# First stage of a decoder mixer layer: squares two blocks ahead, row scaling on GpSimd, gate weights behind x

### Which function is being tuned?

```python
def rmsnorm(x, w):
    xf = x.astype(jnp.float32)
    y = xf * lax.rsqrt(jnp.mean(xf * xf, axis=-1, keepdims=True) + EPS)
    return (y * w.astype(jnp.float32)).astype(x.dtype)

mod = jax.nn.silu(c) @ ada_w + ada_b
shift, scale, gate = jnp.split(mod, 3, axis=-1)
h = rmsnorm(x, norm_pre) * (1.0 + scale[:, None]) + shift[:, None]
proj = h @ w_in
...
beta = jax.nn.sigmoid(beta_raw)
g = -jnp.exp(a_log) * jax.nn.softplus(alpha_raw + dt_bias)
...
post = rmsnorm(merged @ w_o, norm_post)
y = (x + gate[:, None] * post).astype(x.dtype)
```

### What does the change do?

ScalarE squares blocks 0 and 1 ahead of the first eviction, and the block after next behind the evictions of blocks 0 and 1, no longer a tile between two evictions. The 16 multiplies `xh` go from VectorE to GpSimd. GpSimd issues the load of `w_head[0]` behind its first block of them and `ada(4)`, `ada(5)` (the gates' weights) behind its last. The gates' products move: the first stands ahead of the matmuls `b` and `g`. VectorE does the additions of the gates alone, and GpSimd the multiplies with `gn`. VectorE does `pre` ahead of `post`.

```diff
@@ -508,12 +508,12 @@
         s_x = [sem(f"x_in{i}") for i in range(8)]; s_xs = sem("xs_in"); s_wg = sem("wg_in")
         g_ones = sem("g_ones"); g_keep = sem("g_keep"); s_gs = sem("gate_spill"); d_id = sem("d_id")
         a_silu = sem("a_silu"); p_ct = sem("p_ct"); d_ct = sem("d_ct")
-        p_mod = sem("p_mod"); d_mod = sem("d_mod"); p_gate = sem("p_gate"); d_gate = sem("d_gate")
+        p_mod = sem("p_mod"); d_mod = sem("d_mod"); p_gate = sem("p_gate"); d_gate = sem("d_gate"); g_gate = sem("g_gate")
         a_fac = sem("a_fac"); d_fac = sem("d_fac")
 
         a_xs = count("a_xs", "sq ln rstd"); d_xs = count("d_xs", "xh mul add"); p_xs = sem("p_xs")
 
-        a_x = count("a_x", "sq0 sq1 sq2 sq3 ln rstd"); d_x = count("d_x", "xh0 xh1 xh2 xh3")
+        a_x = count("a_x", "sq0 sq1 sq2 sq3 ln rstd"); g_x = count("g_x", "xh0 xh1 xh2 xh3")
         p_x = count("p_x", " ".join(f"t{k}" for k in range(8)))
         a_h = count("a_h", "ev0 ev2 ev4 ev6"); d_h = count("d_h", "ev1 ev3 ev5 ev7")
 
@@ -545,7 +545,7 @@
                 sp.dma_start(out=cbufq[:].rearrange("p a b c -> p (a b c)"), in_=cbufq_d).then_inc(s_cb, 16)
                 sp.wait_ge(s_const, 16 * 5)
                 sp.wait_ge(s_cb, 32)
-                sp.wait_ge(d_gate, 8)
+                sp.wait_ge(g_gate, 4)
                 sp.dma_start(out=gn_d, in_=gn).then_inc(s_gs, 16)
                 sp.dma_start(out=gns_d, in_=gns).then_inc(s_gs, 16)
                 sp.wait_ge(s_gs, 32)
@@ -573,12 +573,27 @@
                     g.dma_start(out=maskb[:, c * 128:(c + 1) * 128], in_=maskb_d).then_inc(s_mk[c], 16)
                 g.dma_start(out=sel24[:], in_=sel24_d).then_inc(s_mk[0], 16)
                 g.dma_start(out=mkb[:].rearrange("p t l n -> p (t l n)"), in_=mks_d).then_inc(s_mk[0], 16)
-                g.wait_ge(p_mod, 4)
-                g.dma_start(out=wts[0][:], in_=wt3(w_head[0])).then_inc(s_w[0], 16)
+                for b in range(4):
+                    g.wait_ge(a_x.sem, a_x.at(b, "rstd"))
+                    for j in range(4):
+                        i = 4 * b + j
+                        x = xt[i // 2][:, i % 2 * D:(i % 2 + 1) * D]
+                        g_x.up(g.tensor_scalar(out=x, in0=x, scalar1=rstd[:, i:i + 1], scalar2=0.0, op0=ALU.mult, op1=ALU.add), b, f"xh{j}")
+                    if b == 0:
+                        g.wait_ge(p_mod, 4)
+                        g.dma_start(out=wts[0][:], in_=wt3(w_head[0])).then_inc(s_w[0], 16)
                 ada(4)
                 ada(5)
                 for c in range(4):
                     g.wait_ge(s_mk[c], 16 if c else 48)
+                g.wait_ge(s_gn, 16)
+                for h in range(2):
+                    cs_ = slice(h * 512, (h + 1) * 512)
+                    g.wait_ge(d_gate, 2 * h + 1)
+                    g.tensor_tensor(out=gns[:, cs_], in0=gns[:, cs_], in1=gn[0:NS, cs_], op=ALU.mult).then_inc(g_gate, 1)
+                    g.wait_ge(d_gate, 2 * h + 2)
+                    g.wait_ge(g_gate, 2 * h + 1)
+                    g.tensor_tensor(out=gn[:, cs_], in0=gn[:, cs_], in1=gt[:, cs_], op=ALU.mult).then_inc(g_gate, 1)
 
             @block.scalar
             def _(act):
@@ -619,9 +634,10 @@
                 a_xs.up(act.activation(out=rstd[0:NS, 16:17], in_=ssx[0:NS, 16:17], func=AF.Ln, bias=epsc[0:NS, 0:1], scale=1.0 / D), 0, "ln")
                 act.wait_ge(a_xs.sem, a_xs.at(0, "ln"))
                 a_xs.up(act.activation(out=rstd[0:NS, 16:17], in_=rstd[0:NS, 16:17], func=AF.Exp, scale=-0.5), 0, "rstd")
-                for j in range(4):
-                    sq(0, j)
-                rstds(0)
+                for b in range(2):
+                    for j in range(4):
+                        sq(b, j)
+                    rstds(b)
                 act.wait_ge(d_mod, 6)
                 for b in range(4):
                     for j in range(4):
@@ -629,10 +645,10 @@
                         act.wait_ge(p_x.sem, p_x.at(b, f"t{k}"))
                         a_h.up(act.activation(out=hT[:, k, b * 512:(b + 1) * 512], in_=B[m % 6][:, :], func=AF.Identity,
                                               bias=modfm[:, k, 0:1], scale=a_p[:, k:k + 1]), b, f"ev{k}")
-                        if b < 3:
-                            sq(b + 1, j)
-                    if b < 3:
-                        rstds(b + 1)
+                    if b < 2:
+                        for j in range(4):
+                            sq(b + 2, j)
+                        rstds(b + 2)
                     if b:
                         for n in LATER[b - 1]:
                             soft(n)
@@ -664,6 +680,17 @@
                     for k in range(8):
                         ins = pe.matmul(out=B[6 + n % 2][0:16, 0:w], lhsT=wab[:, k, :], rhs=hT[:, k, t0:t0 + w], start=(k == 0), stop=(k == 7))
                     ins.then_inc(p_g, 1)
+
+                def gate(g):
+                    pe.wait_ge(s_ada[g % 3], 32)
+                    if g == 5:
+                        pe.wait_ge(d_gate, 2)
+                    for k in range(8):
+                        ins = pe.matmul(out=B[4][0:NS, :], lhsT=sc17[:, k, 1:17], rhs=adat[g % 3][:, k, :], start=(k == 0), stop=(k == 7))
+                    ins.then_inc(p_gate, 1)
+                    for k in range(8):
+                        ins = pe.matmul(out=B[6][:, :], lhsT=scTp[:, k, :], rhs=adat[g % 3][:, k, :], start=(k == 0), stop=(k == 7))
+                    ins.then_inc(p_gate, 1)
                 pe.wait_ge(s_id, 16)
                 pe.wait_ge(a_silu, 1)
                 for half in range(2):
@@ -691,7 +718,7 @@
                     ins = pe.transpose(out=B[6][:, k * NS:(k + 1) * NS], in_=xs[0:NS, k * 128:(k + 1) * 128], identity=ident[0:NS, 0:NS])
                 ins.then_inc(p_xs, 1)
                 for b in range(4):
-                    pe.wait_ge(d_x.sem, d_x.at(b, "xh3"))
+                    pe.wait_ge(g_x.sem, g_x.at(b, "xh3"))
                     for k in range(8):
                         m = 8 * b + k
                         if m >= 6:
@@ -716,20 +743,12 @@
                 for c in range(16):
                     ins = pe.transpose(out=(B[0], B[1])[c // 8][:, :].bitcast(BF16)[0:24, c % 8 * 128:(c % 8 + 1) * 128], in_=stk[:, c, :], identity=identb[:])
                 p_gt.up(ins, 0, "rows")
+                gate(4)
                 pe.wait_ge(s_const, 16 * 5)
                 pe.wait_ge(d_g.sem, d_g.at(0, "tb"))
                 p_gt.up(pe.matmul(out=B[2][:, 0:128], lhsT=pick[:, 128:256], rhs=tb1, start=True, stop=True), 0, "b")
                 p_gt.up(pe.matmul(out=B[3][:, 0:128], lhsT=pick[:, 0:128], rhs=tb1, start=True, stop=True), 0, "g")
-                for g in range(4, 6):
-                    pe.wait_ge(s_ada[g % 3], 32)
-                    if g == 5:
-                        pe.wait_ge(d_gate, 4)
-                    for k in range(8):
-                        ins = pe.matmul(out=B[4][0:NS, :], lhsT=sc17[:, k, 1:17], rhs=adat[g % 3][:, k, :], start=(k == 0), stop=(k == 7))
-                    ins.then_inc(p_gate, 1)
-                    for k in range(8):
-                        ins = pe.matmul(out=B[6][:, :], lhsT=scTp[:, k, :], rhs=adat[g % 3][:, k, :], start=(k == 0), stop=(k == 7))
-                    ins.then_inc(p_gate, 1)
+                gate(5)
 
             @block.vector
             def _(dve):
@@ -753,6 +772,14 @@
                             ins = dve.tensor_tensor_scan(out=gcb[:, c * 128:(c + 1) * 128], data0=keep16[:, :], data1=lg[:, c * 128:(c + 1) * 128],
                                                          initial=0.0, op0=ALU.mult, op1=ALU.add)
                         return ins
+                def gate(h):
+                    cs_ = slice(h * 512, (h + 1) * 512)
+                    dve.wait_ge(s_gt, 16)
+                    dve.wait_ge(p_gate, 2 * h + 1)
+                    dve.tensor_tensor(out=gns[:, cs_], in0=B[4][0:NS, :], in1=gt[0:NS, cs_], op=ALU.add).then_inc(d_gate, 1)
+                    dve.wait_ge(p_gate, 2 * h + 2)
+                    dve.wait_ge(d_gate, 2 * h + 1)
+                    dve.tensor_tensor(out=gt[:, cs_], in0=B[6][:, :], in1=gt[:, cs_], op=ALU.add).then_inc(d_gate, 1)
                 npre = vecs[:, V_NPRE:V_NPRE + 8]
                 dve.wait_ge(s_id, 16)
                 dve.tensor_copy(out=identb[:], in_=ident[:]).then_inc(d_id, 1)
@@ -786,14 +813,6 @@
                 dve.wait_ge(g_keep, 2)
                 dve.wait_ge(d_fac, 1)
                 for b in range(4):
-                    dve.wait_ge(a_x.sem, a_x.at(b, "rstd"))
-                    for j in range(4):
-                        i = 4 * b + j
-                        x = xt[i // 2][:, i % 2 * D:(i % 2 + 1) * D]
-                        d_x.up(dve.tensor_scalar(out=x, in0=x, scalar1=rstd[:, i:i + 1], scalar2=None, op0=ALU.mult), b, f"xh{j}")
-                    if b >= 2:
-                        for n in LATER[b - 2]:
-                            post(n)
                     for j in range(4):
```

(18 more changed lines are left out.)

### What did one profiled run look like?

How to read it: one execution, slowest core, us unless ns; L and a number is a source line. 1 busy time by engine, 2 the same in 40 slices (tenths; PEclk the granted TensorE clock), 3 DMA queues, 4 the chain that set the end, 5 groups by cost and what they waited for, 6 DMA issues and landing times. The chain is left out here.

```text
span 1409.7 us, 28857 instructions; the slowest of 8 cores (1403.8 to 1409.7 us)
## 1 busy us (share of the span) xinstructions
PE 1139.6 (81%) x8891; PEld 633.6 (45%) x9032; DVE 791.3 (56%) x1396; ACT 795.3 (56%) x1600; POOL 462.6 (33%) x746
## 2 busy tenths in 40 slices
PE   1355779888778888888898888889974699999997
PEld 1332345444444444554555545555642244444442
DVE  0355477676766685675866868778542112333334
ACT  1451476876987777777666657756552113333332
POOL 2000335244334244434562727554452110111110
PEclk9877999999988988998999989999885798999999
DMA  9940603103103102212312330213269811131114
GB/s 165 229 141 1 120 9 50 24 13 64 19 17 52 27 9 51 37 48 55 85 32 63 65 83 13 71 21 86 75 97 171 246 10 74 60 119 61 60 60 149
DMA packets 58914, 99.78 MB, mean 71 GB/s; under 512 B 12792, under 2 KB 38936, under 8 KB 55184
## 3 DMA queue, kind: packets, MB, share of 16 engines
q0 software_dynamic: 9456, 33.97, 15.6%
q1 hardware_dynamic: 49312, 63.98, 14.5%
HBM read 105.24 MB, written 27.11 MB: 94 GB/s over the span
## 5 line engine op out<-in xcount | busy, mean ns | idle before, releaser
L1283 PE MATMUL ps_B<-sb_hT,sb_wt 128*128 128x512 bf16 x976 | 266.9, 401 | 21.4 <-PEq L525 5.4
L1345 PE MATMUL ps_B<-sb_hT,sb_arena 128*128 128x512 bf16 x974 | 264.0, 395 | 19.3 <-ACT sb_arena L1519 4.3
L63 ACT ACT_TABLE_LOAD x162 | 207.8, 1283 | 72.1 <-PE ps_B L1846 24.9
L1639 DVE SCALAR_TENSOR_TENSOR sb_arena<-sb_arena,sb_vecs 128x1024 f32<-128x1024 f32 x144 | 206.7, 1437 | 28.2 <-POOL sb_arena L1098 24.6
L1589 ACT ACTIVATE sb_arena<-ps_B 128x256 bf16<-128x256 f32 x224 | 87.5, 396 | 113.7 <-PE ps_B L1392 112.7
L1846 PE MATMUL ps_B<-sb_hT,sb_arena 128*128 128x512 bf16 (+1 forms) x627 | 126.9, 342 | 26.6 <-PEq L1000 22.9
L1283 PEld LDWEIGHTS ps_B<-sb_hT,sb_wt 128*128 128x128 bf16 x1024 | 92.7, 101 | 111.9 <-issue 40.1
L1345 PEld LDWEIGHTS ps_B<-sb_hT,sb_arena 128*128 128x128 bf16 x1024 | 90.4, 100 | 98.4 <-issue 30.2
L1901 DVE TENSOR_TENSOR sb_arena<-ps_B,sb_arena 128x512 f32<-128x512 f32 (+1 forms) x66 | 44.8, 678 | 154.8 <-PE ps_B L1846 122.2
L1878 ACT ACTIVATE sb_arena<-ps_B 128x512 bf16<-128x512 f32 (+1 forms) x66 | 38.8, 587 | 129.0 <-PE ps_B L1846 128.8
L1697 DVE CAST_PREDICATED sb_arena<-sb_mkb,ps_B 128x256 bf16<-128x256 uint16 x160 | 69.0, 432 | 69.9 <-PE ps_B L1402 69.2
(11 more groups left out here) (278 smaller groups left out, 2262.0 us busy)
## 6 DMA issues: line engine op xcount, KB each, us to landing
sb_arena<-xp SPq DMA_DIRECT2D x8, 1024.0 KB, 34.9
sb_wt<-w_head POOLq DMA_DIRECT2D x8, 1024.0 KB, 11.0
sb_arena<-w_bra POOLq DMA_DIRECT2D x32, 256.0 KB, 5.3
S_s<-sb_arena SPq DMA_DIRECT2D x8, 1024.0 KB, 5.7
sb_arena<-xp SPq DMA_DIRECT2D x16, 512.0 KB, 4.0
y_p<-sb_arena SPq DMA_DIRECT2D x16, 512.0 KB, 2.9
sb_wt<-ada_w POOLq DMA_DIRECT2D x4, 1024.0 KB, 17.0
za_scratch<-sb_arena SPq DMA_DIRECT2D x32, 128.0 KB, 2.9
```

The lines of the kernel that those rows point to most:

```text
L63: self.act.preload_act_table_set(self.SETS[name])
L1283: ins = pe.matmul(out=B[0][:, :], lhsT=wt[:, k, j * 128:(j + 1) * 128], rhs=hT[:, k, t0:t0 + 512], start=(k == 0), stop=(k == 7))
L1345: ins = pe.matmul(out=B[1][:, :], lhsT=wA[:, j, k, :], rhs=hT[:, k, t0:t0 + 512], start=(k == 0), stop=(k == 7))
L1639: d_c[j].up(dve.scalar_tensor_tensor(out=acc, in0=pres[j][:, t:t + HW], scalar=vecs[:, V_CB + t * 24 + ch:V_CB + t * 24 + ch + 1], in1=acc ...
```

### How long did it take before?

| of the kernel before | value |
|---|---|
| median of 3 runs | 1411.51 us |
| the profiled execution's own time | 1414.63 us |
| its span in the profile (core 4, the slowest) | 1409.7 us |
| spans of the 8 cores | 1403.8 to 1409.7 us |
| granted TensorE clock, mean per core | 0.908 to 0.913 |
| busy over the whole span: PE, DVE, ACT, POOL | 81%, 56%, 56%, 33% |
| busy in 0 to 140 us: PE, DVE, ACT, POOL | 52.58, 54.20, 43.42, 8.70 us |
| DMA share in 70 to 80 us, 80 to 90 us, 90 to 100 us | 0.98, 0.57, 0.00 |
| granted clock in 50 to 60, 60 to 70, 70 to 80, 80 to 90, 90 to 100 us | 0.96, 0.53, 0.81, 0.50, 0.84 |

### What did the forecast say?

The prediction took the first stage to be bound by its loads, then by a chain. It summed 18.5 + 1.5 = 20 us off 1411.5 to 1391.5 us, range 1384 to 1401.

### What happened to the run time?

Change in run time: -1.5%.

The changed kernel takes 1392.09 us, the median of 4 runs (1390.53 to 1393.55). The kernel before took 1412.24 us on the same chip (4 runs, 1409.52 to 1425.21), so the medians differ by 20.1 us. The ratio is 0.9845, with a 95% interval of 0.9822 to 0.9868, which is 18.6 to 25.1 us.

What follows compares the result with a forecast made beforehand.

Steps and rivals of the forecast that it cites:

- the tail that makes the gates: End of first stage: earlier first gate product and additions split from multiplies give 2 us, less 0.6 for slower last multiply.
- The first term: First stage: block 3's transposes start near 80 to 81 us, some 18.5 us earlier.
- the loads would come about 12 us earlier: Late loads of x, with two 1 MB weight loads taken from in front: fifth near 60 us, last near 72.
- GpSimd's scaling is a cost of 5.2 us a block: Scaling of x's tiles in the first stage: GpSimd needs 1.29 us a tile, 5.2 a block, against VectorE's 2.7.
- squaring ahead gives the factors near 75 us: ScalarE in the first stage: squaring block 3 ahead gives its factors near 75 us, not 96.
- block 0's evictions start some 4 us later: First stage: block 0's evictions start some 4 us later behind block 1's squares, which later waits hide.
- the work behind the last block moves with it: First stage behind block 3's transposes: the work moves with their start, some 18.5 us earlier.
- the stage's end moves the kernel's end: End of first stage: all gains are on the path, since the spill ends the stage and all engines meet there.
- the feared slowdown of GpSimd: Scaling beside VectorE's evictions: over 4 us a tile would end the stage some 12 us later; slower by over 0.3%: 0.02.

### Why was the prediction right, and where it was off?

The forecast was 1391.5 us, 20 us off; measured were 1392.09 us, 20.1 us less than the kernel before on the same chip, and 20.8 us off the first stage. The sum of the forecast was 18.5 us for an earlier start of the last block's transposes and 1.5 us for the tail that makes the gates. The first term held; that the total came so close is partly luck, as two misses, of 3.2 us and of 1.7 us on core 4, had opposite signs.

**The main cause.** The last block's transposes start at 80.8 us instead of 99.3 us, and the first stage's end moves with them. Three edits share this, and with any one of them taken out more than half of the stage's gain is gone. The weights were loaded among x's last transfers: the first tile of block 2 was squared at 75.23 us, behind a wait of 6.67 us for its load, and is now squared at 57.98 us without one. With the weights loaded ahead of x's last loads again and all else of the change kept, the stage ends 11.9 us later and the kernel takes 1401.5 us. With the new order of loads as the only edit, the stage ends 10.7 us earlier than before, and the kernel takes 1402.2 us. Then a loop is the limit, at 13.4 us a block: evictions, then the squares of the next block among them, then the scaling, then the next transposes. Squaring two blocks ahead and scaling on GpSimd break this loop together. Blocks 1, 2 and 3 now start at 60.2, 72.5 and 80.8 us, 12.3 and 8.3 us apart, the longer gap with 4.20 us of waiting for the sixth load in it.

**That the loads would come about 12 us earlier (the fifth near 60 us, the last near 72), and block 3's transposes start near 80 to 81: right.** The fifth load is there by 57.98 us. The share of time in which the DMA engines are busy falls below 0.8 in 71 to 72 us, and in 84 to 85 us in the kernel before (the forecast had read 88), 13 us later. The DMA work per MB was read from the queues and held, 6.1 and 3.3 us a MB after against 6.2 and 3.2 before. The Trainium skill, "DMA: Bandwidth & Descriptors", section "Issuing engines are not separate DMA queues", says that transfers begun by different engines run on the same 16 engines and interleave. The traces agree: with GpSimd's three weight loads issued from 40.4 us on, x's fifth load was waited for until 75.2 us; with two of them issued only at 80.3 us it was there by 58.0.

**That GpSimd's scaling is a cost of 5.2 us a block against VectorE's 2.7: this step failed as a reading of what the move does.** The size was a little high: four tiles take 4.41 us. But the move is needed. With nothing but the scaling put back on VectorE the kernel took 1402.4 us and the stage ended 11.3 us later, since VectorE comes to it only behind the evictions and sums that stand before it in its program, 12.9 us after the factors of block 3 are ready. The forecast used the earlier factors without asking whether VectorE could have used them. Its sum came out right because the change had moved the scaling. Whether an earlier place in VectorE's program would have served as well was not measured.

**That squaring ahead gives the factors near 75 us, not 96: right** (75.8 us). What it is worth had not been said. With nothing but the squares put back between the evictions the kernel took 1406.7 us and the stage ended 16.3 us later. That is most of the gain, though the loads, the scaling and the tail were as changed.

**That block 0's evictions start some 4 us later and that later waits hide it: right in kind.** ScalarE's first eviction starts at 55.3 us instead of 49.6, 5.7 us later, and block 1's transposes start at 60.2 us all the same, 6.4 us earlier than before.

**That the gates' tail gives 2 us less 0.6: this term was too small.** From the end of the running sums to the spill it is 23.5 us before and 18.9 us after (means of the 8 cores), 4.6 us less, and with nothing but the old tail put back it is 23.7 us. Two lines of each timeline, before and then after, show the two gate products.

```profile
127.31 3.58 PE L728 MATMUL ps_B<-sb_wt,sb_arena 128*16 128x512 bf16 x8
...
134.91 1.89 PE L728 MATMUL ps_B<-sb_gws,sb_arena 128*16 128x512 bf16 x8 [2.18 <-DVE sb_arena L844]
```

```profile
107.16 2.81 PE L689 MATMUL ps_B<-sb_wt,sb_arena 128*16 128x512 bf16 x8
...
112.81 1.89 PE L689 MATMUL ps_B<-sb_gws,sb_arena 128*16 128x512 bf16 x8 [0.38 <-DVE sb_arena L782]
```

The second product started 10.8 us behind the last transposes of the sums before and 5.5 us after. Three things make that up. The first product now starts directly behind these transposes and no longer 3.2 us later, behind VectorE's copies and the two small matmuls; counted from its start, 0.2 us before the transposes end in the trace, this is 3.4 us. The multiply is no longer waited for, which is 0.8 us. And the first product is itself shorter: before, it ran at a granted clock of 0.50 to 0.53, close to the 1.2 GHz level, up to 131 us; now the granted clock is 0.50 up to 109 us and 1.00 (2.4 GHz) behind it, with the second half of the product. From its start to VectorE's addition it takes 6.0 us before and 4.9 us after (means of the 8 cores), 1.1 us less. On two cores of the changed kernel its first eight matmuls ran at the lower level throughout, 3.62 us, and their tails are 19.7 and 19.9 us against 18.4 to 18.8 us on the others. GpSimd's slower multiply takes 0.7 us back. The forecast had put 2 us on the wait and the multiply together, which gave 4.2, and nothing on the clock.

**That the work behind the last block moves with it: this step failed, by 1.7 us.** From the start of block 3's transposes to the end of the sums it took 17.6 us before and takes 19.3 us after. The cause is the new order of VectorE's work on the sums. Before, VectorE did the running sums of block 1 (`post`) ahead of block 3's evictions, while TensorE transposed. Now they stand behind these evictions and behind the first step (`pre`) of block 2's sums, but ahead of that of block 3. The timelines of core 4, before and then after:

```profile
100.27 1.36 DVE L753 TENSOR_TENSOR_SCAN sb_arena<-sb_arena 16x128 f32<-16x128 f32 x4
...
107.81 0.79 DVE L739 TENSOR_SCALAR sb_arena<-ps_B,sb_hv 16x512 f32<-16x512 f32 x1
...
110.04 0.80 DVE L739 TENSOR_SCALAR sb_arena<-ps_B,sb_hv 16x512 f32<-16x512 f32 x1 [0.65 <-PE ps_B L665]
```

```profile
89.17 0.79 DVE L758 TENSOR_SCALAR sb_arena<-ps_B,sb_hv 16x512 f32<-16x512 f32 x1
89.39 3.57 PE L681 MATMUL ps_B<-sb_hT,sb_arena 128*16 128x512 bf16 x8 [1.52 <-DVE sb_hT L819]
...
92.03 1.36 DVE L772 TENSOR_TENSOR_SCAN sb_arena<-sb_arena 16x128 f32<-16x128 f32 x4
93.32 0.77 DVE L758 TENSOR_SCALAR sb_arena<-ps_B,sb_hv 16x512 f32<-16x512 f32 x1
```

The two `pre` (L739 before, L758 after) start 2.23 us apart before and 4.15 us apart after, in the latter case with the scans of block 1 between them. From the first of them to the end of the sums VectorE took 9.1 us on each of the 8 cores of both kernels with the old order (the kernel before, and it with the loads moved alone), and 11.0 us on each of the 8 cores of the five with the new order: 1.9 us more, of which 0.2 us came back ahead of them. TensorE's clock is not the reason, though it fell too. The last part of the alpha and beta product took 3.57 us on core 4, at a granted clock of 0.50, against 1.89 us at 1.00 before. But it ends at 92.96 us, before VectorE takes it up at 93.32 us without a wait, and on six of the 8 cores it took 1.89 us as before and VectorE its 11.0 us all the same. No run put this order back alone.

On core 4 the two misses, 3.2 us too little for the tail and 1.7 us not counted, partly cancelled: 18.5 and 4.7 less 1.7 are 21.5 us, and the spill goes out 21.4 us earlier there.

**That the stage's end moves the kernel's end: right.** What lies behind the spill took 1267.4 us before and 1264.7 us after (means of the 8 cores).

### What carries over to other kernels?

Where several engines hand a block around, look for two limits: the loads, and the loop that appears once the loads are early. Ask of each step not what it costs on another engine but where it stands in the program of the engine that does it: a slower engine that was free at the right time won 11 us over a faster one that came to the step late in its program. The reverse holds too: small work put behind the last block's evictions, where nothing hides it, cost 1.9 us. And test such edits both alone and by putting one back: alone the loads gave 10.7 us of the stage's 20.8, and putting back any one of loads, scaling and squares cost it 11 to 16 us.

### What did the runs show of the hardware?

GpSimd and VectorE held each other up, but only in some pairs. In the kernel with the squares put back between the evictions, four scans of VectorE with two SBUF inputs took 4.64 us while GpSimd scaled tiles, and 1.36 us alone; GpSimd's four tiles took 4.93 us beside them, and 4.41 us alone. In the changed kernel one of VectorE's 128x128 multiplies took four times as long beside a multiply of GpSimd. The timeline:

```profile
112.87 1.27 POOL L596 TENSOR_TENSOR sb_arena<-sb_arena 128x512 f32<-128x512 f32 x1 [0.71 <-DVE sb_arena L782]
113.08 1.21 DVE L854 SCALAR_TENSOR_TENSOR sb_nbe_bc<-sb_bet_bc,sb_eg_bc 128x128 f32<-128x128 f32 x1 [0.41 <-ACT sb_eg_bc L662]
```

The same multiply took 0.29 us in the kernel before, and 0.29 us again in the changed kernel with the gates' multiplies back on VectorE. Here it ends 0.15 us behind GpSimd's, as if it had waited for its end. VectorE's evictions from PSUM took 0.81 us with or without GpSimd at work beside them. The Trainium skill, "SBUF — State Buffer", section "Who interferes with whom", says that a VectorE instruction with two SBUF inputs contends with a GpSimd instruction that reads SBUF, that such contention is an exclusive lock in which the order of issue decides who waits, and that one with at most one SBUF input outside the two-port modes is not held up. By that rule the scans and the multiply wait and the evictions don't, and the traces agree. It also fits that the feared slowdown of GpSimd beside VectorE's evictions, over 4 us a tile, did not come: its tiles took 1.10 us each, 4.41 us for four in every block of the changed kernel.
